# Reading the moving operand of the matmuls from its two halves in turn

**Profile.** The page is one execution under the profiler, slowest core; times in us unless marked ns, Lnnn a source line. Parts: engine busy times, 40 slices in busy tenths (PEclk is TensorE's granted clock), DMA queues, the critical chain, the costliest instruction groups (busy, mean ns, idle before and its releaser), DMA issues.

```text
span 4052.6 us, 59941 instructions
## 1 busy us (share of the span) xinstructions
PE 3887.6 (96%) x25080; PEld 3073.2 (76%) x25080; DVE 2531.8 (62%) x4297; ACT 1961.2 (48%) x3260; POOL 240.5 (6%) x213
## 2 busy tenths in 40 slices
PE   7999999999989999989999989999999999899998
PEld 5855788877867888868878667888788887578886
DVE  4288589985275899954456855544544469655445
ACT  3366588884364888842234434322423344343222
POOL 0033100000021000010000000000000000000000
PEclk9999999999999999999999999999999999899999
DMA  5464399982202999932222101222222221012221
GB/s 234 185 231 186 139 426 416 415 338 104 86 21 87 402 418 414 370 121 104 94 87 90 38 24 45 102 88 94 94 104 104 85 98 47 3 43 104 86 101 68
DMA packets 62566, 637.83 MB, mean 157 GB/s; under 512 B 6567, under 2 KB 6823, under 8 KB 27480
## 3 DMA queue, kind: packets, MB, share of 16 engines
q1 hardware_dynamic: 47032, 578.42, 36.3%
q0 software_dynamic: 8640, 31.46, 2.1%
q10 hardware_dynamic: 6624, 24.12, 1.5%
HBM read 603.52 MB, written 35.69 MB: 158 GB/s over the span
## 4 chain that ended last, share of the span: by engine, by line
PE 80%; DVE 12%; ACT 5%; issue 2%; DMA 1%; POOL 0%; DVEq 0%; POOLq 0%; SPq 0%; ACTq 0%
PE ps L366 13%; PE ps L370 13%; PE ps L371 13%; PE ps L1567 4%; PE ps L1569 4%; PE ps L1568 4%; DVE wbuf_r L347 3%; PE ps L1589 2%; PE ps L1588 2%; PE ps L1587 2%; DVE arena L3332 1%; DVE arena L3330 1%; PE ps L622 1%; PE ps L415 1%; PE ps L416 1%
## 5 line engine op out<-in xcount | busy, mean ns | idle before, releaser
L370 PE MATMUL ps<-arena_r,wbuf_r 128*128 128x512 f32 x2688 | 1047.5, 390 | 0.0
L347 DVE TENSOR_TENSOR wbuf_r<-slot,wbuf_r 128x512 fp32r<-128x512 f32 (+2 forms) x824 | 587.0, 723 | 652.6 <-ACT wbuf_r L337 651.1
L337 ACT ACTIVATE wbuf_r<-slot 128x512 fp32r<-128x512 f32 (+2 forms) x824 | 498.9, 613 | 623.3 <-PE ps L371 532.2
L366 PE MATMUL ps<-hT_r,wbuf_r 128*128 128x512 f32 x2016 | 794.7, 394 | 5.4 <-DVE arena_r L771 4.4
L371 PE MATMUL ps<-hT_r,wbuf_r 128*128 128x512 f32 x2016 | 786.1, 390 | 0.0
L370 PEld LDWEIGHTS ps<-arena_r,wbuf_r 128*128 128x128 f32 x2688 | 505.7, 188 | 104.7 <-issue 2.6
L366 PEld LDWEIGHTS ps<-hT_r,wbuf_r 128*128 128x128 f32 x2016 | 379.3, 188 | 95.3 <-issue 5.8
L371 PEld LDWEIGHTS ps<-hT_r,wbuf_r 128*128 128x128 f32 x2016 | 379.3, 188 | 80.0
L366 PE MATMUL ps<-arena_r,wbuf_r 128*128 128x512 f32 x704 | 277.3, 394 | 0.9 <-DVE arena_r L2780 0.9
L371 PE MATMUL ps<-arena_r,wbuf_r 128*128 128x512 f32 x672 | 261.4, 389 | 0.0
L1435 DVE TENSOR_TENSOR arena_r<-arena,arena_r 128x1024 fp32r<-128x1024 f32 x164 | 195.9, 1220 | 45.6 <-ACT arena_r L1428 45.2
(11 more groups left out here) (582 smaller groups left out, 7011.8 us busy)
## 6 DMA issues: line engine op xcount, KB each, us to landing
arena<-in_moe SPq DMA_DIRECT2D x82, 2048.0 KB, 10.6
slot<-in_moe SPq DMA_DIRECT2D x56, 2048.0 KB, 10.4
slot<-in_gu SPq DMA_DIRECT2D x40, 2048.0 KB, 7.7
slot<-in_ada SPq DMA_DIRECT2D x20, 2048.0 KB, 8.0
slot<-in_down SPq DMA_DIRECT2D x16, 2048.0 KB, 7.8
slot<-in_win SPq DMA_DIRECT2D x12, 2048.0 KB, 7.7
yrow<-arena ACTq DMA_DIRECT2D x46, 512.0 KB, 10.8
slot<-in_hgrn SPq DMA_DIRECT2D x8, 2048.0 KB, 7.9
```

The source lines that it names most:

```text
L337: a.activation(hi[:, 0:w], src[:, off:off + w], ACT.Copy).then_inc(*act.mark(c.name, "hi", i))
L347: v.tensor_tensor(lo[:, 0:w], src[:, off:off + w], hi[:, 0:w].bitcast(F32), ALU.subtract) \
L366: p.matmul(bank, hi[:, cs], rh[:, k, :], start=k == 0, stop=False, skip_group_check=True)
L370: p.matmul(bank, hi[:, cs], rl[:, k, :], start=False, stop=False, skip_group_check=True)
```

**Old kernel.**

- time, median of 3: 4058.69 us (4055.4 to 4058.89)
- profiled execution: 4054.44 us, span 4052.6 us
- TensorE busy: 3887.6 us, 96%
- VectorE, ScalarE busy: 2531.8 us, 62%; 1961.2 us, 48%
- mean granted TensorE clock: 0.985
- chain that ended last: PE 80%, DVE 12%, ACT 5%

**Computes.**

```python
def swiglu(h, w_gate, w_up, w_down):
    return (jax.nn.silu(h @ w_gate) * (h @ w_up)) @ w_down
...
    def expert_block(args):
        xblk, e = args
        return (jax.nn.silu(xblk @ w1[e]) * (xblk @ w3[e])) @ w2[e]
```

**Change tried.** A float32 row of 512 columns was read as 0, 1, 2, ..., 511. Now it is read as 0, 256, 1, 257, ..., 255, 511, an access pattern whose inner step is 256 elements and whose outer step is one; `by_halves` builds it. What a matmul writes into PSUM stays contiguous, so the columns of the bank are now in that order. Three ways follow. Where weights move (experts, the token-wise projections, the span masks), the host stores them permuted (`_halved`), so that the product comes out in order. Where activations move and VectorE empties the bank (feed-forward gate, up and down, and the output projections), it reads the bank with a step of two (`by_pairs`) and writes the two halves in order. The remaining projections (sparse attention, the HGRN projections of L2115, the mixers' input projections) pass `in_order` and read as before, and so do the 264-column products.

```diff
+def by_halves(x):
+    return x.rearrange("p (a b) -> p b a", a=2)
+def in_order(x):
+    return x
+def by_pairs(x):
+    return x.rearrange("p (b a) -> p a b", a=2)
+def in_halves(x):
+    return x.rearrange("p (a b) -> p a b", a=2)
...
-        def lin3_pe(p, c, ps, pieces, name, count, rh, rl, end, kt=8, ready=None, first=0, stacked=False):
+        def lin3_pe(p, c, ps, pieces, name, count, rh, rl, end, kt=8, ready=None, first=0, stacked=False, cols=by_halves):
...
-                    p.matmul(bank, hi[:, cs], rh[:, k, :], start=k == 0, stop=False, skip_group_check=True)
+                    p.matmul(bank, hi[:, cs], cols(rh[:, k, :]), start=k == 0, stop=False, skip_group_check=True)
...
-                        p.matmul(bank, hi[:, cs], rl[:, k, :], start=False, stop=False, skip_group_check=True)
-                        t = p.matmul(bank, lo[:, cs], rh[:, k, :], start=False, stop=k == kt - 1, skip_group_check=True)
+                        p.matmul(bank, hi[:, cs], cols(rl[:, k, :]), start=False, stop=False, skip_group_check=True)
+                        t = p.matmul(bank, lo[:, cs], cols(rh[:, k, :]), start=False, stop=k == kt - 1, skip_group_check=True)
...
+                hi_cols, lo_cols = (by_halves(x) if width == 512 else x for x in (hi, lo))
...
-                            p.matmul(bank, xh[:, ks], hi[:, cs], start=k == 0, stop=False, skip_group_check=True)
+                            p.matmul(bank, xh[:, ks], by_halves(hi[:, cs]), start=k == 0, stop=False, skip_group_check=True)
...
-                    v.tensor_tensor(sg, bank, rs_row, ALU.mult).then_inc(*dve.mark(n, "gate", part, f))
+                    v.tensor_tensor(in_halves(sg), by_pairs(bank), in_halves(rs_row), ALU.mult).then_inc(*dve.mark(n, "gate", part, f))
...
-                    v.scalar_tensor_tensor(out=xT[:, i, :], in0=m.ps.buf((n, "down", part, i)), scalar=0.5, in1=xT[:, i, :],
+                    v.scalar_tensor_tensor(out=in_halves(xT[:, i, :]), in0=by_pairs(m.ps.buf((n, "down", part, i))),
+                                           scalar=0.5, in1=in_halves(xT[:, i, :]),
...
+def _halved(w):
+    return np.ascontiguousarray(w.reshape(*w.shape[:-1], -1, 256, 2).swapaxes(-1, -2)).reshape(w.shape)
...
-    out["moe"] = np.concatenate([m1, m3, m2], axis=1)
+    out["moe"] = _halved(np.concatenate([m1, m3, m2], axis=1))
```

More of the change, by code:

```diff
@@ L365, in lin3_pe @@
                     cs = slice(k % 4 * 128, k % 4 * 128 + 128)
-                    p.matmul(bank, hi[:, cs], rh[:, k, :], start=k == 0, stop=False, skip_group_check=True)
+                    p.matmul(bank, hi[:, cs], cols(rh[:, k, :]), start=k == 0, stop=False, skip_group_check=True)
                     if stacked and k == kt - 1:
-                        t = p.matmul(bank, lo[0:64, cs], rh[0:64, k, :], start=False, stop=True, skip_group_check=True)
+                        t = p.matmul(bank, lo[0:64, cs], cols(rh[0:64, k, :]), start=False, stop=True, skip_group_check=True)
                     else:
-                        p.matmul(bank, hi[:, cs], rl[:, k, :], start=False, stop=False, skip_group_check=True)
-                        t = p.matmul(bank, lo[:, cs], rh[:, k, :], start=False, stop=k == kt - 1, skip_group_check=True)
+                        p.matmul(bank, hi[:, cs], cols(rl[:, k, :]), start=False, stop=False, skip_group_check=True)
+                        t = p.matmul(bank, lo[:, cs], cols(rh[:, k, :]), start=False, stop=k == kt - 1, skip_group_check=True)
                     if k % 4 == 3 or k == kt - 1:
@@ L374, in lin3_pe, with two3_pe @@
                 pe.also(*name, i)
-        def two3_pe(p, c, ps, pieces, name, tiles, rh, rl, end, by, ready):
+        def two3_pe(p, c, ps, pieces, name, tiles, rh, rl, end, by, ready, cols=by_halves):
             bank = [ps.take((*name, i), end(i)) for i in tiles]
@@ L392, in two3_pe @@
                         cs = slice(k % 4 * 128, k % 4 * 128 + 128)
-                        p.matmul(bank[j], hi[:, cs], rh[:, k, :], start=k == 0, stop=False, skip_group_check=True)
-                        p.matmul(bank[j], hi[:, cs], rl[:, k, :], start=False, stop=False, skip_group_check=True)
-                        t = p.matmul(bank[j], lo[:, cs], rh[:, k, :], start=False, stop=k == 7, skip_group_check=True)
+                        p.matmul(bank[j], hi[:, cs], cols(rh[:, k, :]), start=k == 0, stop=False, skip_group_check=True)
+                        p.matmul(bank[j], hi[:, cs], cols(rl[:, k, :]), start=False, stop=False, skip_group_check=True)
+                        t = p.matmul(bank[j], lo[:, cs], cols(rh[:, k, :]), start=False, stop=k == 7, skip_group_check=True)
                     if k % 4 == 3:
@@ L412, in tok3_pe @@
                     pe.wait_ge(*ready(k))
+                hi_cols, lo_cols = (by_halves(x) if width == 512 else x for x in (hi, lo))
                 for t4 in range(4):
                     o, cs = bank[t4][:, 0:width], slice(t4 * 128, t4 * 128 + 128)
-                    p.matmul(o, rh[:, k, cs], hi, start=k == 0, stop=False, skip_group_check=True)
-                    p.matmul(o, rl[:, k, cs], hi, start=False, stop=False, skip_group_check=True)
-                    t = p.matmul(o, rh[:, k, cs], lo, start=False, stop=k == 7, skip_group_check=True)
+                    p.matmul(o, rh[:, k, cs], hi_cols, start=k == 0, stop=False, skip_group_check=True)
+                    p.matmul(o, rl[:, k, cs], hi_cols, start=False, stop=False, skip_group_check=True)
+                    t = p.matmul(o, rh[:, k, cs], lo_cols, start=False, stop=k == 7, skip_group_check=True)
                 t.then_inc(*pe.mark(c.name, "used", n))
@@ L845, in nsa_proj_pe @@
             lin3_pe(p, nsa.cuts, nsa.ps, pieces, ("nsa", "raw"), 4, hTr, nsa.hl, lambda i: (act, "nsa", "raw", i),
-                    ready=lambda k: dve.at("pre", "lo", k))
+                    ready=lambda k: dve.at("pre", "lo", k), cols=in_order)
             pre_row_pe(p)
@@ L849, in nsa_proj_pe @@
                 lin3_pe(p, nsa.cuts, nsa.ps, pieces, ("nsa", "proj", i), 1, hTr, nsa.hl,
-                        lambda _: (act, "nsa", "norm", i, "sq"))
+                        lambda _: (act, "nsa", "norm", i, "sq"), cols=in_order)
                 if 0 < i < 5:
@@ L855, in nsa_proj_pe @@
             q_sums(11)
-            lin3_pe(p, nsa.cuts, nsa.ps, pieces, ("nsa", "gates"), 1, hTr, nsa.hl, lambda _: (act, "nsa", "sigmoid"))
+            lin3_pe(p, nsa.cuts, nsa.ps, pieces, ("nsa", "gates"), 1, hTr, nsa.hl, lambda _: (act, "nsa", "sigmoid"), cols=in_order)
             bank = nsa.ps.take("gates", (dve, "nsa", "gates"))
@@ L1311, in res_dve @@
                 dve.wait_ge(*pe.at(m.name, "out", i))
-                v.scalar_tensor_tensor(out=xT[:, i, :], in0=m.ps.buf((m.name, "out", i)), scalar=gate[:, i:i + 1],
-                                       in1=xT[:, i, :], op0=ALU.mult, op1=ALU.add).then_inc(*dve.mark(m.name, "out", i))
+                v.scalar_tensor_tensor(out=in_halves(xT[:, i, :]), in0=by_pairs(m.ps.buf((m.name, "out", i))),
+                                       scalar=gate[:, i:i + 1],
+                                       in1=in_halves(xT[:, i, :]), op0=ALU.mult, op1=ALU.add).then_inc(*dve.mark(m.name, "out", i))
         def moe_plan(l, resid):
@@ L1566, in up @@
                             ks = slice(k * 128, k * 128 + 128)
-                            p.matmul(bank, xh[:, ks], hi[:, cs], start=k == 0, stop=False, skip_group_check=True)
-                            p.matmul(bank, xl[:, ks], hi[:, cs], start=False, stop=False, skip_group_check=True)
-                            t = p.matmul(bank, xh[:, ks], lo[:, cs], start=False, stop=k == 7, skip_group_check=True)
+                            p.matmul(bank, xh[:, ks], by_halves(hi[:, cs]), start=k == 0, stop=False, skip_group_check=True)
+                            p.matmul(bank, xl[:, ks], by_halves(hi[:, cs]), start=False, stop=False, skip_group_check=True)
+                            t = p.matmul(bank, xh[:, ks], by_halves(lo[:, cs]), start=False, stop=k == 7, skip_group_check=True)
                         t.then_inc(*pe.mark(n, "used", b, side, j))
@@ L1586, in down @@
                         cs = slice(hf * 512, hf * 512 + 512)
-                        p.matmul(bank[hf], ah[:, ks], hi[:, cs], start=k == 0, stop=False, skip_group_check=True)
-                        p.matmul(bank[hf], al[:, ks], hi[:, cs], start=False, stop=False, skip_group_check=True)
-                        t = p.matmul(bank[hf], ah[:, ks], lo[:, cs], start=False, stop=k == 3, skip_group_check=True)
+                        p.matmul(bank[hf], ah[:, ks], by_halves(hi[:, cs]), start=k == 0, stop=False, skip_group_check=True)
+                        p.matmul(bank[hf], al[:, ks], by_halves(hi[:, cs]), start=False, stop=False, skip_group_check=True)
+                        t = p.matmul(bank[hf], ah[:, ks], by_halves(lo[:, cs]), start=False, stop=k == 3, skip_group_check=True)
```

(47 more changed lines are left out.)

**Forecast.** TensorE was taken to bound the kernel where the change acts. 7,584 matmuls times 6.6 ns gave 50 us, nothing for experts or evictions: 4059 - 50 = about 4009 us, range 3950 to 4080.

**After the run.** New time over old: 0.9753, so faster.

| | before | after |
|---|---|---|
| time, median of 4 | 4057.05 us (4045.49 to 4058.89) | 3954.55 us (3950.49 to 3959.37) |
| ratio, 95% interval | | 0.9753 (0.9735 to 0.9772) |
| profiled execution | 4054.44 us, span 4052.6 | 3959.37 us, span 3957.6 |
| matmuls of 512 columns that the change reads by halves: from start to start | 226.7 ns | 215.8 ns |

The change saves about 100 us. The last line of the table is the undisturbed distance: the mean of the distances within 3 ns of their median, between neighbouring matmuls read in the same order, over the whole trace. The first view is the timeline of TensorE in the kernel after, in a feed-forward block; it answers to the earlier trace rows.

What follows compares the result with a forecast made beforehand.

Steps and rivals of the forecast that it cites:

- the fixed part: 512-column matmuls outside the experts: 6.5 ns each, independent of columns, not counted as gain; if won too, 99 us.
- the experts: Expert stages: 3,312 matmuls read by halves win nothing, because the DMA engines are busy throughout (share 1.01).
- Time is lost per column and could be won back by alternating.: 512-column matmuls outside the experts: about 6.6 ns each lost in proportion to columns; removable on 7,584 matmuls, 50 us.
- The evictions cost nothing.: Reordering eviction on VectorE (689 ns now): room beside 5.4 us of matmuls per tile, so nothing added.
- The strongest way to the other side: All 10,896 matmuls read by halves: each column costs a second column's time, about 2400 us, ending at 6450; chance a quarter.

**Why the prediction was right in direction and half as large as the measurement.**

The forecast was 4009 us, 50 us less than before; measured were 3954.55 us in place of 4057.05, about 102 us less. The main cause of the measured outcome: TensorE, which sets the pace of the dense stages, takes 215.8 ns in place of 226.7 for a matmul of 512 columns when it reads the moving operand from two halves in turn; 10.9 ns on 10,896 matmuls are 119 us. About 10 of them are held back in the experts; what holds back the remaining 6 or so was not traced. With the permuted reading taken out and the strided evictions left in, the kernel took 4052.1 us where the one before took 4054.7: the reading is all of it. Two steps of the prediction made it too small, the fixed part (33 us) and the experts (26 us).

- *Time is lost per column and could be won back by alternating.* Right, and the step that carried the direction. In order a column costs (226.7 - 120.0)/248 = 0.430 ns; by halves, with 264-column products read that way too, (215.8 - 112.5)/248 = 0.417 ns, one clock cycle at the granted 2.4 GHz. The split of the in-order time is only a line through two widths: the 264-column starts come 117 and 123 ns apart by turns, with 120 as their mean, so the loss does not grow evenly with the columns.
- *The part that does not grow with the columns, 6.5 ns, stays; so 6.6 ns are won per matmul.* This step failed: the prediction gave no reason why that part should stay. The 264-column products won 7.5 ns, of which by this split their columns explain 264 x 0.0137 = 3.6; about 4 ns of the fixed part went as well. The gain is 10.9 ns, not 6.6, so 7,584 matmuls outside the experts were worth 83 us and not 50. The prediction had 13.1 ns, fixed part and all, as its upper bound, 99 us. The measured gain comes near that bound by luck: the bound was for the matmuls outside the experts alone, and 26 us of the gain are the experts'.
- *Nothing is won in the experts, since the DMA engines are busy throughout.* This step failed too. With the experts' reading alone put back in order, the kernel took 3979.3 us, ratio 0.9812 against 0.9753: they bring about 24 us. The profile before had said so: in the window of the experts TensorE was busy 100.00 of 100 us and in the list of waits no engine waited for a fetch of weights. A DMA share of one did not mean that TensorE waited for what the DMA engines brought. With TensorE faster, VectorE's cut of the weights (VectorE is 94% busy there) ended last in some 20 blocks of 23, which kept back about 10 of the 36 us due there.
- *The evictions cost nothing.* Right: 689 ns with and without the step of two, and the same time with them alone (ratio 0.9996, 0.9985 to 1.0008).
- *The strongest way to the other side: every column costs a second column's time, some 6450 us.* It did not happen to this order, but it is a real trap next to it. The Trainium skill, "SBUF — State Buffer" (Door 1), says that reading wants at least two hits on a 16-byte line and pays for each access that changes lines. The trace disagrees where the rule was applied: in the change every read is on another line than the one before, and no other order was faster than its 216 ns. For one stream with a step of two columns, which has two hits on each line one after the other, the rule promises full speed, and the matmul took 451 ns, twice the 227 of in order. In single streams with steps of 4 and 16 columns, and with 4, 8 and 16 streams in turn, every read changes lines too, and there the penalty that the rule gives was seen: 461 and 433 ns, and 283, 487 and 435.

**What to carry to other kernels.**

Where TensorE is the limit and moves 4-byte operands, measure the distance from start to start against columns times one clock cycle; if there is a gap, try two streams in turn, column by column, at least 16 bytes apart (only fp32r operands were tried here), and let the eviction on VectorE or the layout of stored weights put the order back at no cost. Don't go to four streams or more, to runs, or to a single stream with a step: each was slower than plain order. And take a DMA share of one for a limit only if the list of waits has an engine waiting for a landing.

**What the runs showed of the hardware that was not expected.**

- Even plain contiguous reading of an fp32r moving operand was not at the pace of one column per clock cycle: 226.7 ns for 512 columns, which would be 213 ns, both in the experts with a DMA share of 1.01 and in the feed-forward with 0.23. In the experts one distance in six (551 of 3,264) was longer still, mostly 231 to 236 ns; by halves none of these was left.
- Two streams in turn bring 512 columns to 216 ns, down to 16 bytes between them, and a column to 0.417 ns (from 264 and 512 columns by halves); four streams take 283 ns for 512 columns, eight 487, and sixteen less than eight, 435.
- VectorE reads a PSUM bank of float32 with a step of two as fast as without one, 689 ns for 512 columns in the scalar-tensor-tensor form and 692 in tensor-tensor.
